# Two-layer fp32 block on one core: the opening modulation in two parts, a new final norm, moved scalings

### What is the reference?

```python
c_act = jax.nn.silu(c)
for i in range(DEPTH):                                  # DEPTH = 2
    mod = c_act @ ada_w[i] + ada_b[i]                   # 1024 -> 9 * 1024
    sh1, sc1, g1, sh2, sc2, g2, sh3, sc3, g3 = jnp.split(mod, N_MOD, axis=-1)
    h = modulate(rms_norm(x, ln_ffn1[i]), sh1, sc1)     # norm * (1 + sc) + sh
    x = x + 0.5 * g1[:, None, :] * swiglu(h, ffn1_wg[i], ffn1_wu[i], ffn1_wd[i])
    h = modulate(rms_norm(x, ln_mix[i]), sh2, sc2)
    mix = diff_attention(h, ...) if i == 0 else spatial_gating(h, ...)
    x = x + g2[:, None, :] * mix
    h = modulate(rms_norm(x, ln_ffn2[i]), sh3, sc3)
    x = x + 0.5 * g3[:, None, :] * swiglu(h, ffn2_wg[i], ffn2_wu[i], ffn2_wd[i])
    x = rms_norm(x, ln_out[i])
x = x + hgrn2_mixer(rms_norm(x, norm_mix))
x = x + squared_relu_mlp(rms_norm(x, norm_mlp))
return rms_norm(x, norm_final)
```

### Which lines change?

The first modulation is taken in two parts: shift and scale columns 0 to 511 (256 shift columns on TensorE, the other 768 on VectorE), then 512 to 1023. x and the second part come by SyncE's queue, the small rows stand behind the first part. The squares of x are summed by token. The first tile runs on whole blocks of 512 tokens, and the second part is worked in after its fourth block. The final norm's gain goes on ahead of the transposes and its root behind them. The scalings of x by a layer's last norm move behind the products of the up projection. The steps of the modulation are spread evenly over the pairs, ScalarE casts ahead of the squares where a down projection started early, and the early output products in the attention tail change order.

```diff
 def ada_steps(op, i):
-    first = 2 if op.ada == 20 else op.ada // pairs
-    ...
+    return range(op.c0 + op.ada * i // pairs, op.c0 + op.ada * (i + 1) // pairs)
...
-            b, k = (r - 2) // 3, 2 * ((r - 2) % 3)
+            b, k = ((0, 0), (0, 2), (1, 0), (1, 2), (0, 4), (1, 4))[r - 2]
             fill("wo", 0, b, k, k + 2)
...
# SyncE, opening
             first_chunk(0)
-            for kb in range(4):
-                first_row(kb)
-            small_rows(0, 6)
-            first_chunk(1)
-            small_rows(6, 12)
-            first_row(4)
-            first_row(5)
-            small_rows(12, len(rows))
+            sp.dma_start(x_nat, ins["x"][0].rearrange("(t p) d -> p t d", p=P)).then_inc(xin, 16)
+            for q in range(4):
+                if q % 2 == 0:
+                    sp.dma_start(ada_a[:, 2 * q:2 * q + 4, 0:TW], first_w[:, 2 * q:2 * q + 4, TW:2 * TW])\
+                      .then_inc(ada_sh_in[q // 2], 16)
+                sp.dma_start(ada_a[:, 2 * q:2 * q + 2, TW:3 * TW], first_w[:, 2 * q:2 * q + 2, D:D + 2 * TW])\
+                  .then_inc(ada_sc_in[q], 16)
+            small_rows(0, len(rows))
             weight(0, 0, tile_src("ffn1_wg", 0, 0, KB)[:, :, 0:TW], skip_wait=True)
-            first_row(6)
-            first_row(7)
+            for q in range(4):
+                if q == 1:
+                    sp.wait_ge(init_p, 9)
+                    sp.wait_ge(sq_done, 4)
+                if q >= 2:
+                    sp.wait_ge(ada_dv_ok, 2 * q - 2)
+                sp.dma_start(ada_b[q][:, :, 0:TW], first_w[:, 2 * q:2 * q + 2, 3 * TW:4 * TW]).then_inc(ada_b_in[q], 16)
+                sp.dma_start(ada_b[q][:, :, TW:3 * TW], first_w[:, 2 * q:2 * q + 2, D + 2 * TW:2 * D])\
+                  .then_inc(ada_b_in[q], 16)
+                if q == 1:
+                    first_chunk(1)
             sp.wait_ge(ada_pe_ok, 1)
             weight(1, 1, tile_src("ffn1_wu", 0, 0, KB)[:, :, 0:TW], skip_wait=True)
...
# ScalarE, opening
-            for kb in range(6):
-                x_block(kb)
-                ...
+            for tb in range(TB):
+                act.activation(x[:, tb * D:(tb + 1) * D], x_nat[:, tb, :], ACT.Square,
+                               accum_out=stat[:, 8 + tb:9 + tb]).then_inc(sq_done, 1 if tb < TB - 1 else 7)
+            act.wait_ge(sq_done, 10)
+            for kb in range(DB):
                 x_block(kb)
...
# VectorE, opening: behind row_a(0..7), the copy of vec and first_mod(0, 5)
+            start_scaled(0)
+            start_scaled(1)
+            for kb in range(4):
+                if kb < 2:
+                    start_scaled(kb + 2)
+                start_low(kb)
+                row_b(2 * kb)
+                row_b(2 * kb + 1)
+            dve.wait_ge(ada_mm, 1)
+            link(first_mod(4, 3))
+            dve.memset(small[:, 5:6], 0.0).then_inc(mod_ok, 1)
+            start_scaled(4)
+            start_scaled(5)
+            for kb in range(4, DB):
+                if kb < 6:
+                    start_scaled(kb + 2)
+                start_low(kb)
...
# VectorE, a norm with `pre` ahead of an up projection: scale_x two blocks at a time, behind each pair's products
+                        if op.then != "up":
+                            scale_x(op, range(DB))
...
+                        if pre_norm and op.t0 == pre_norm.t0:
+                            scale_x(pre_norm, (2 * i, 2 * i + 1))
...
# TensorE, the first tile
+            def start_units(op):
+                w_half(op.t0, 0)
+                for kb in range(KB):
+                    if kb == 4:
+                        pe.wait_ge(ada_dv_ok, 2 * KB)
+                        first_sums(3, ada_b_acc, (6, 7, 12, 13, 14, 15)).then_inc(ada_mm, 1)
+                        w_half(op.t0, 1)
+                    pe.wait_ge(h_lo_s, 2 * kb + 2)
+                    for b in range(2):
+                        mm = product(ps[b][:], w_hi_t[:, 0, kb, b * P:(b + 1) * P], w_lo_t[:, 0, kb, b * P:(b + 1) * P],
+                                     blk(h_hi, kb), blk(h_lo, kb), kb == 0, kb == KB - 1)
+                        if kb == KB - 1:
+                            mm.then_inc(blk_mm, 1)
+                    if kb == 3:
+                        first_ada(1)
...
# the end: ScalarE (gained), TensorE (natural, token_sums)
+            def gained(op, kb, cols):
+                act.activation(fin_g[:, kb, cols], blk(x, kb)[:, cols], ACT.Copy, scale=gain_col(op, kb))\
+                   .then_inc(fin_x, 1)
...
+                for tb in (2 * half, 2 * half + 1):
+                    mm = pe.matmul(ps[7][:, tb:tb + 1], ssq[:, tb * P:(tb + 1) * P], ones[:, 0:1], start=True, stop=True)
+                mm.then_inc(ssum_mm, 1)
...
                                 half_unit(ps[2][:, 0:HS], 1, 0, 1, op.kb, 4).then_inc(blk_mm, 1)
+                                if op.then == "final":
+                                    for n in range(4):
+                                        natural(n)
                                 half_unit(ps[3][:, 0:HS], 1, 1, 1, op.kb).then_inc(blk_mm, 1)
...
-                    for t in range(3 if op.last else 4):
+                        if op.early:
+                            conv(t % 2, nxt + t)
                         if op.last:
                             ...
-                        conv(t % 2, nxt + t)
+                        if not op.early:
+                            conv(t % 2, nxt + t)
```

More of the change, by code:

```diff
@@ L90, in ada_steps @@
     pairs = op.nb // 2
-    first = 2 if op.ada == 20 else op.ada // pairs
-    rest = op.ada - first
-    bounds = [0] + [first + rest * k // (pairs - 1) for k in range(pairs)]
-    return range(op.c0 + bounds[i], op.c0 + bounds[i + 1])
+    return range(op.c0 + op.ada * i // pairs, op.c0 + op.ada * (i + 1) // pairs)
 def make_plan():
@@ L417, in build_program @@
         ada_raw = scr[:, 4096:8192].rearrange("p (s n) -> p s n", s=4)
-        ada_pe = [w_raw[:, 1], scr[:, 6144:8192].rearrange("p (k n) -> p k n", k=KB)]
-        ada_dv = scr[:, 0:6144].rearrange("p (k n) -> p k n", k=4)
-        ada_dv_acc = hidden[:, 2560:4096]
+        ada_pe = [w_raw[:, 1], scr[:, 8192:10240].rearrange("p (k n) -> p k n", k=KB)]
+        ada_a = scr[:, 0:6144].rearrange("p (k n) -> p k n", k=KB)
+        ada_a_acc = hidden[:, 2560:3328]
+        ada_b = [scr[:, c:c + 1536].rearrange("p (k n) -> p k n", k=2) for c in (6144, 10240, 0, 1536)]
+        ada_b_acc = hidden[:, 3328:4096]
         x_nat = scr[:, 8192:12288].rearrange("p (t d) -> p t d", t=TB)
@@ L433, in build_program @@
         b_strip = hidden[0:HEADS, 0:STRIP]
-        X_BANK = (0, 1, 2, 3, 4, 6, 7, 0)
+        X_BANK = (6, 7, 0, 1, 2, 3, 4, 0)
+        fin_g = scr[:, 4096:8192].rearrange("p (k t) -> p k t", k=DB)
+        FIN_BANK = (0, 1, 6, 4, 5, 0, 1, 6)
         fin_nat = scr[:, 0:4096].rearrange("p (t d) -> p t d", t=TB)
@@ L470, in build_program @@
         x_init = sem("x_init")
-        ada_dv_in = [sem(f"ada_dv_in{i}") for i in range(4)]
+        ada_sh_in = [sem(f"ada_sh_in{i}") for i in range(2)]
+        ada_sc_in = [sem(f"ada_sc_in{i}") for i in range(4)]
+        ada_b_in = [sem(f"ada_b_in{i}") for i in range(4)]
+        first_mm = sem("first_mm")
+        pat_in = sem("pat_in")
         ada_dv_ok = sem("ada_dv_ok")
@@ L986, in x_block @@
                 act.copy(blk(x, kb), ps[X_BANK[kb]][:]).then_inc(x_init, 1)
-            for kb in range(6):
-                x_block(kb)
[L990 to L1001, removed]
+            act.wait_ge(xin, 16)
+            for tb in range(TB):
[3 more added lines that the diff above has]
+            for kb in range(DB):
+                x_block(kb)
             pres = 0
@@ L1006, in _ @@
                     late = op.down
-                    root_half(op.n0, 0, op.pre)
[L1008 to L1020, removed]
+                    if late is None:
+                        act.wait_ge(ssum_mm, 2)
+                        act.activation(ps[6][:], ps[6][:], ACT.Ln, bias=eps, scale=1.0 / D).then_inc(ln_ok, 1)
+                        lns[0] += 1
+                        act.wait_ge(ln_ok, lns[0])
+                        act.activation(ps[6][:], ps[6][:], ACT.Exp, scale=-0.5).then_inc(root_ok, 2)
+                        conv(0, 0)
+                        for kb in range(DB):
+                            act.wait_ge(h_t, op.h0 + 2 * kb + 2)
+                            act.activation(blk(h_hi, kb), H_BANK[kb % 3][:], ACT.Identity, bias=shift_col(op, kb))\
+                               .then_inc(h_hi_s, 2)
+                            if kb == 3:
+                                conv(1, 1)
+                        act.wait_ge(init_d, 2)
+                        act.activation(small[:, 6:8], small[:, 6:8], ACT.Exp).then_inc(init_a, 1)
+                        act.preload_act_table(ACT.Silu)
+                        continue
@@ new lines, in _ @@
+                    if op.kind == "final":
+                        for half in range(2):
```

(190 more changed lines are left out.)

25 lines of the change are left out of this document (6 added, 19 removed).

### What did one profiled run look like?

One profiled execution on the slowest core, in us unless ns is written; L12 is line 12 of the kernel. 1 busy time (PEld: TensorE's weight loads), 2 busy tenths in 40 slices (PEclk: granted clock), 3 DMA queues, 4 the chain that ended last, 5 costly groups with the idle time before them and its releaser, 6 DMA issues.

```text
span 2648.0 us, 30661 instructions
## 1 busy us (share of the span) xinstructions
PE 2593.1 (98%) x12780; PEld 2155.9 (81%) x12780; DVE 1092.8 (41%) x1563; ACT 890.0 (34%) x1361; POOL 1000.3 (38%) x404
## 2 busy tenths in 40 slices
PE   6999999999999999999999999999999999999998
PEld 5788888776888888788888988888888888888887
DVE  5635254454532225844345254211164555512213
ACT  4222225565422223422224333222252333423322
POOL 1445444221454544444444434444430000444442
PEclk8999999999999999999999999999999999999999
DMA  6555344211333343455452324233232221232331
GB/s 242 202 183 199 119 155 130 67 56 48 112 127 127 127 135 124 163 167 183 135 187 88 109 80 163 92 101 100 89 96 64 64 64 49 90 102 96 96 96 64
DMA packets 249088, 310.56 MB, mean 117 GB/s; under 512 B 7356, under 2 KB 228301, under 8 KB 248950
## 3 DMA queue, kind: packets, MB, share of 16 engines
q1 hardware_dynamic: 245962, 304.94, 34.9%
q10 hardware_dynamic: 2988, 3.66, 0.4%
HBM read 306.46 MB, written 4.74 MB: 118 GB/s over the span
## 4 chain that ended last, share of the span: by engine, by line
PE 93%; DVE 3%; DMA 1%; issue 1%; ACT 1%; POOL 0%; SPq 0%; DVEq 0%; ACTq 0%
PE bank L1773 20%; PE bank L1768 20%; PE bank L1769 20%; PE bank L1785 5%; PE bank L1786 5%; PE bank L1790 5%; PE bank L1751 2%; PE bank L1696 2%; PE bank L1752 2%; PE bank L1753 2%; PE bank L1800 1%; PE bank L1801 1%; PE bank L1802 1%; PE bank L1613 1%; PE bank L1633 1%
## 5 line engine op out<-in xcount | busy, mean ns | idle before, releaser
L757 POOL TENSOR_TENSOR w_lo_t<-w_raw,w_hi_t 128x1024 fp32r<-128x1024 f32 (+1 forms) x400 | 1000.1, 2520 | 1617.2 <-ACT w_hi_t L910 1617.0
L910 ACT CAST w_hi_t<-w_raw 128x1024 fp32r<-128x1024 f32 (+1 forms) x432 | 424.9, 1032 | 688.2 <-PE bank L1773 582.6
L1768 PE MATMUL bank<-h_hi,w_hi_t 128*128 128x512 f32 x1648 | 644.4, 391 | 5.2 <-issue 2.7
L1769 PE MATMUL bank<-h_lo,w_hi_t 128*128 128x512 f32 x1648 | 643.2, 390 | 0.0
L1773 PE MATMUL bank<-h_hi,w_lo_t 128*128 128x512 f32 x1648 | 415.2, 391 | 0.0
L1768 PEld LDWEIGHTS bank<-h_hi,w_hi_t 128*128 128x128 f32 x1648 | 310.6, 188 | 71.1 <-issue 3.6
L1769 PEld LDWEIGHTS bank<-h_lo,w_hi_t 128*128 128x128 f32 x1648 | 310.6, 188 | 64.4 <-issue 0.2
L1773 PEld LDWEIGHTS bank<-h_hi,w_lo_t 128*128 128x128 f32 x1648 | 309.3, 188 | 63.9
L1323 DVE SCALAR_TENSOR_TENSOR scr<-scr,cact 128x1024 f32<-128x1024 f32 x112 | 257.7, 2301 | 89.4 <-DMA scr<-in_ada_w 81.2
L1768 PE MATMUL bank<-act_hi,w_hi_t 128*128 128x512 f32 x720 | 280.3, 389 | 1.3 <-ACT w_hi_t L910 1.2
L1769 PE MATMUL bank<-act_lo,w_hi_t 128*128 128x512 f32 x720 | 280.1, 389 | 0.0
(11 more groups left out here) (251 smaller groups left out, 3377.4 us busy)
## 6 DMA issues: line engine op xcount, KB each, us to landing
scr<-in_ada_w SPq DMA_DIRECT2D x128, 512.0 KB, 6.8
w_raw<-in_ffn_wg SPq DMA_DIRECT2D x44, 1024.0 KB, 5.3
w_raw<-in_ffn_wu SPq DMA_DIRECT2D x44, 1024.0 KB, 5.4
w_raw<-in_ffn_wd SPq DMA_DIRECT2D x32, 1024.0 KB, 5.3
w_raw<-in_mlp_w SPq DMA_DIRECT2D x32, 1024.0 KB, 5.4
w_raw<-in_hgrn_w_in SPq DMA_DIRECT2D x16, 1024.0 KB, 5.6
w_raw<-in_ffn_wd SPq DMA_DIRECT2D x16, 768.0 KB, 4.7
w_raw<-in_attn_w_qkv SPq DMA_DIRECT2D x12, 1024.0 KB, 5.1
```

Of the source, the lines that this page charges most:

```text
L757: nc.gpsimd.tensor_tensor(w_lo_t[:, t % 2, k], w_raw[:, t % 2, k], w_hi_t[:, t % 2, k].bitcast(F32), ALU.subtract).then_inc(w_lo, 1)
L910: act.copy(w_hi_t[:, slot, k], w_raw[:, slot, k]).then_inc(w_hi, 1)
L1768: pe.matmul(dst, w, blk(m_hi, kb), start=kb == 0, stop=False)
L1769: pe.matmul(dst, w, blk(m_lo, kb), start=False, stop=False)
```

### How long did it take before?

| | us |
|---|---|
| median of 3 runs | 2646.62 (2646.04 to 2647.33) |
| the profiled execution's own time | 2649.84 |
| its span | 2648.0 |
| TensorE busy in the span | 2593.1 (98%), granted clock 0.992 on average |
| VectorE / ScalarE / GpSimd busy | 1092.8 / 890.0 / 1000.3 |

### What happened to the run time?

The kernel needs nearly the same time, 0.17% less.

The changed kernel takes 2641.66 us (median of 14 runs, 2639.08 to 2643.57), against 2646.45 us before (14 runs, 2644.27 to 2648.85): 0.9983 of the time, 95% interval 0.9976 to 0.9990. That is 4.8 us faster, where 20 were forecast. It is outside the stated range.

The account below looks back on a forecast made before the run. TensorE was taken to bound the kernel, busy 98% of the span, so its waits count. The terms 9 + 4 + 4 + 3 = 20 us took 2646.6 to about 2626.5 us, range 2617 to 2637.

Parts of the forecast that it names:

- opening: Start to end of first tile: first product near 28 to 32 us, tile end near 55 instead of 63.96; 9 us gained.
- even steps: Modulation steps evened over the pairs: the 2.73 us pause and the restart at 0.59 us per matmul close; 4 us.
- middle: Scalings of x moved behind the products, most of 2.5 us; earlier casts and attention tail order, perhaps 1.5; together 4 us.
- end: After the last product: half the transposes, about 2 us, move ahead; a square, sums, two evictions, store remain; some 3 us.
- the way to the other side: Issue queue fills, small rows and first weights land late, first tile ends at 66, attention order adds waits: 2648 us.
- the first pause: TensorE's 2.73 us pause, VectorE inside six modulation steps of one pair; forecast to close, within the 4 us.
- part of 1.5 us: Earlier casts and new order in the attention tail: perhaps 1.5 us gained together.

### Why was the prediction wrong?

The forecast was 20 us, as 9 (opening) + 4 (even steps) + 4 (middle) + 3 (end). The change gave 4.8. Its direction was right. The failed step is the opening's: that the first tile, started some 20 us sooner, would also end 9 us sooner.

**The opening: 9 forecast, none measured.** This is the main cause of the small outcome. The start of the first tile was forecast at 28 to 32 us and came at 34.4 (49.7 before). Its end was forecast at 55 and came at 63.0 (64.0 before). With the old opening put back into the changed kernel, the time was 2641.3 us, against 2641.7 with the new one, a difference inside the intervals. The lead is used up inside the tile, by TensorE's and VectorE's own work. The transfers are a second limit close behind:

- *TensorE's own work for the second part, at half the clock.* The forecast put 7.0 or 3.9 us for the second chunk's 32 matmuls, and let the second half start near 49. It started at 55.8: eight rows on VectorE until 46.3, then 3.9 us of column matmuls, 2.6 us of sums, 3.4 us of gain and steps on VectorE, and a restart at 0.43 us per matmul. These come one after the other behind 46.3, 9.5 us in sum, where a start near 49 leaves 2.7. With the 32 matmuls put behind the first block, they took 7.0 us instead of 3.9 in the profiled execution, as TensorE came to them from waiting, and only 0.6 us were won there. (The median was 2641.0 us, but two of the seven runs took 2635.4 and 2635.6, so what it wins with the clock up is open.)
- *The transfers.* The forecast ranked a full issue queue as the way to the other side, with the small rows and the first weights late and the end of the tile at 66. In part it came: SyncE's issues took up to 3.5 us, the last small row landed at 27.8, when VectorE's first eight rows were just done too (27.6), and so the first `h` came at 34.3. The same 13.11 MB took 10856 packets instead of 7687 and arrived some 5 us later. But the second tile's weights landed at 45.5 and both their parts were ready at 51.3, well before the tile ended, so they did not hold it. With all the compute of the second part left out, the fifth block waited behind the cast of those weights, and the second tile started at 56.9 instead of 62.9 by TensorE's timeline: the compute costs 6 us, and the order of the weights' cast on ScalarE stands next. That kernel still took 2643.1 us, as it also declared the modulation done later, and TensorE waited 6.5 us for the steps behind that. What could be won with both limits removed was not tried.

**The even steps: 4 forecast, 0.7 measured alone, within the noise.** The pause in the first layer's up projection closed as argued. What was missed is that the same function splits the steps in the second layer too, where eight scalings of x stood ahead of them: TensorE's wait there grew from 2.5 to 4.6 us. And 1.8 us of the price read for the first pause, the slow restart, belongs to some executions only; in an execution of another kernel with the same opening and the same pause, the clock stayed up.

**The middle: 4 forecast, near 0 in sum, out of three parts of which one is larger.** The new order of the attention's six early output products, put at part of 1.5 us, gives 4.4 us by itself (2641.6 against 2646.0): it takes away a wait of TensorE of 3.0 us and the fall of the clock behind it. The early casts, counted as a gain, cost 3.8 us: with them undone the kernel took 2637.9 us. They held back ScalarE's squares, the adds of which then ran beside GpSimd in 4.4 instead of 1.5 us, and TensorE waited 2.3 us for the sums of squares, twice. Moving the scalings of x did remove TensorE's wait for VectorE's product in the second layer's first up projection (2.5 to under 1 us). But it made a new one: the first down product there waits for a count of updates of x that the scalings raise, the seventh of them now ends only at 1153.5, and TensorE waits 3.3 us and restarts at the lower clock (0.43 us per matmul). The forecast asked only what the scalings held up, not what waits for them. Over the projection the changed kernel loses 0.7 us of its lead by the traces, and 0.8 more by 1290 us. The scalings were not timed alone, so how that splits between them and the even steps is argued from the traces, not shown.

**The end: 3 forecast, 4.9 read from the traces.** From the last whole blocks of 128x512 on, the lead grows from 3.9 to 8.8 us. The end was not timed alone. The mechanism was right and the size too small. The forecast charged about 2 us for the transposes moved ahead, but behind the last product it left out that the full scalings of x on VectorE go (16 operations of about 0.4 us), and that the first half of the output is stored while TensorE still multiplies.

Added up from the runs and traces (attention order -4.4, even steps -0.7, end -4.9, early casts +3.8, opening about 0): -6.2 us against -4.8 measured. The difference is within the intervals; the moved scalings, which the sum leaves out, may have a part in it.

### What carries over to other kernels?

An earlier first product is worth nothing if the stage that it opens still ends on serial work behind its last input: add up to the end of the stage, by the landing of the next stage's weights too, and price TensorE's work behind a wait at the slow clock. In a queue that runs in order, never put an operation that can wait ahead of a short one on the critical path, and look at what else then runs beside it. Before moving an operation, list the waits that count it, as well as the ones that it holds up. Before changing a shared schedule function, list every stage that calls it; and time the one-line parts alone, since here one of them carried the gain of the whole change and another cost nearly as much.

### What did the runs show of the hardware?

- The same pause of 2.5 to 2.7 us was followed by the clock's lower level (matmuls at 0.43 us) in one execution and not in another of the same opening; 1.6 to 1.8 us hang on it each time. Two such restarts are as much as the profiled execution of before lay above its median (3.4 us).
- 32 matmuls of one column took 6.99 us at the clock's lower level and 3.88 at the higher.
- With 41% more packets and single issues of up to 3.5 us on SyncE, the same bytes arrived about 5 us later in a stage of 45 us. Which of the two did it is not shown.
- Beside GpSimd's low parts, VectorE's add of two 128x512 blocks in SBUF took up to 2.9 us instead of 0.7.
